# Up projection of a trunk layer: the first eight output tiles run on modulated x, and the inverse root multiplies their PSUM sets

## What was changed

For the first eight of the 44 up tiles the product is taken of x times (gain x scale), without root and shift: ACT rounds it (`xa_hi`) and DVE takes the rest (`xa_lo`). Two more columns behind the 640 carry the shift, so the second half of each product has 322 columns. Afterwards DVE multiplies each of these eight PSUM sets by the root (`scale_tile`, into `up_s`), copies the two columns to `wb`, and empties the set; ACT adds them as a bias on the way to `up_x`. The other 36 tiles take h as before, and h is made in part before and in part after the first four `scale_tile` calls. The trios on DVE move from steps 0, 1, 3 to 1, 2, 3; on PE those that were needed in steps 1 (set 1), 2 (set 3) and 4 (set 1) are needed in steps 2 (set 2), 3 (set 2) and 4 (set 1). The waits for empty sets ahead of three `first_group` calls move to just ahead of each set's first matmul.

```diff
--- before.py
+++ after.py
@@ -56,6 +56,7 @@
...
+XA = TOK + 2
@@ -95,7 +96,7 @@
...
-UP_TRIO_STEPS = (0, 1, 3, 4, 6, 7, 9)
+UP_TRIO_STEPS = (1, 2, 3, 4, 6, 7, 9)
@@ -281,7 +283,10 @@
...
-        hx_up = u("hx_up", F0, 2 * TOK, shape=[2, TOK])
+        hx_up = u("hx_up", F0 + 4 * TOK, 2 * TOK, shape=[2, TOK])
+        xa_hi = u("xa_hi", 14 * TOK, DC * XA, F32R, shape=[DC, XA])
+        xa_lo = u("xa_lo", 14 * TOK + DC * XA, DC * XA, F32R, shape=[DC, XA])
+        up_s = [u("up_s0", 12 * TOK, TOK), u("up_s1", E0 + 6424, TOK), u("up_s2", F0 + 2 * TOK, TOK), u("up_s3", F0 + 3 * TOK, TOK)]
@@ -567,7 +576,7 @@
...
-                                last = pe.matmul(ps[:, 2 * s + j, 0:HALF], w, a[:, j * HALF:(j + 1) * HALF],
+                                last = pe.matmul(ps[:, 2 * s + j, 0:HALF + j * extra], w, a[:, j * HALF:(j + 1) * HALF + j * extra],
@@ -595,6 +604,8 @@
...
+                        if k == 0:
+                            begin(L, phase, s, 0)
                         last = step(k, s)
@@ -957,17 +965,26 @@
...
-                for s in range(4):
-                    begin(L, "up", s, 0)
-                first_group(L, "up", h_part, lambda k: pe.wait_ge(h_ready, L * 2 * DC + (DC + k + 1)))
-                def up_step(i, trio=None, ada_set=0):
+                def xa(k):
+                    return xa_hi[:, k, :], xa_lo[:, k, :]
+
+                def h_there(k):
+                    pe.wait_ge(h_ready, L * 2 * DC + (DC + k + 1))
+
+                first_group(L, "up", xa, lambda k: pe.wait_ge(xa_ready, L * DC + k + 1), extra=XA - TOK)
+                def up_step(i, trio=None, ada_set=0, k_wait=None):
                     for j in range(4):
                         pe.wait_ge(set_empty[j], set_use(L, "up", j, 1) + i)
                         if trio is not None and j == ada_set:
                             ada(trio, j)
-                        product(L, "up", i * 2, j, two_blocks(j), h_part, used=(2 * j - 1) % SLOTS)
-
-                with pe.Fori(0, 3) as r:
+                        product(L, "up", i * 2, j, two_blocks(j), h_part, k_wait if j == 0 else None, used=(2 * j - 1) % SLOTS)
+
+                for j in range(4):
+                    pe.wait_ge(set_empty[j], set_use(L, "up", j, 2))
+                    product(L, "up", 2, j, two_blocks(j), xa, used=(2 * j - 1) % SLOTS, extra=XA - TOK)
+                up_step(2, late_trio(L, 2), 2, h_there)
+                up_step(3, late_trio(L, 3), 2)
+                with pe.Fori(1, 3) as r:
                     up_step(r * 3 + 1, late_trio(L, 2) + r * 2, 1)
                     up_step(r * 3 + 2, late_trio(L, 3) + r * 2, 3)
                     up_step(r * 3 + 3)
@@ -1060,6 +1077,10 @@
...
                 keep_inv_rms(L, phase, 1, k, n_inv, inv)
+                rounded_h(n, hx)
+
+            def rounded_h(n, hx):
@@ -1340,8 +1361,38 @@
...
                 keep_inv_rms(L, "gap2", 2, 0, L * NINV + 3, inv_rms)
-                next_h(L, "gap2", 1, L * 2 + 1, L * NINV + 4, hx_up, inv_up)
-
+                for c in range(DC):
+                    ac.wait_ge(x_updated, L * DC + c + 1)
+                    if c == 0:
+                        ac.activation(xa_hi[:, :, TOK:XA], mod_b[:, :, :], ACT.Copy).then_inc(xa_part, 1)
+                    for c0, m, g in REGIONS:
+                        last = ac.activation(xa_hi[:, c, c0:c0 + m], x[:, c, c0:c0 + m], ACT.Copy, scale=mod_a[:, c, g:g + 1])
+                    last.then_inc(xa_part, 1)
+                    if c == 0:
+                        keep_inv_rms(L, "gap2", 1, 1, L * NINV + 4, inv_up)
+                rounded_h(L * 2 + 1, hx_up)
+
+                def up_scaled_tile(i, j):
+
+                    ac.wait_ge(up_scaled, L * 8 + 4 * i + j + 1)
+                    if j % 2 == 0:
+                        ac.wait_ge(up_conv, L * FFC + (j // 2 + 1) + i * 2)
+                    s0 = 2 + SEQ + 2
+                    ac.activation(up_x[:, j, 2:2 + SEQ], up_s[j][:, 0:SEQ], ACT.Identity, bias=wb[:, j, 0:1])
+                    ac.activation(up_x[:, j, s0:s0 + DEC_SEQ], up_s[j][:, SAMPLE0:TOK], ACT.Identity, bias=wb[:, j, 1:2]).then_inc(up_copied, 1)
+                    ac.wait_ge(up_copied, L * (2 * FFC) + (j + 1) + i * 4)
@@ -1350,7 +1401,9 @@
...
-                        ac.wait_ge(set_full[j], set_use(L, "up", j, 1) + i)
+                        scaled = isinstance(i, int) and i < 2
+                        if not scaled:
+                            ac.wait_ge(set_full[j], set_use(L, "up", j, 1) + i)
...
-                        if j % 2 == 0:
-
-                            ac.wait_ge(up_conv, L * FFC + (q + 1) + i * 2)
-                        s0 = 2 + SEQ + 2
-                        ac.activation(up_x[:, j, 2:2 + SEQ], ps[:, 2 * j, 0:SEQ], ACT.Copy)
-                        ac.activation(up_x[:, j, s0:s0 + HALF - SAMPLE0], ps[:, 2 * j, SAMPLE0:HALF], ACT.Copy)
-                        ac.activation(up_x[:, j, s0 + HALF - SAMPLE0:s0 + DEC_SEQ], ps[:, 2 * j + 1, 0:HALF], ACT.Copy).then_inc(up_copied, 1)
-                        ac.wait_ge(up_copied, L * (2 * FFC) + (j + 1) + i * 4)
-                        ac.sem_inc(set_empty[j], 1)
+                        if scaled:
+                            up_scaled_tile(i, j)
+                        else:
+                            up_tile(i, j)
...
                 up_step(0, first=True)
-                with ac.Fori(0, 3) as r:
+                up_step(1)
+                up_step(2, keep="rows", row=ADA_TRIO, trio=(1, 0), ada_set=2)
+                up_step(3, keep="rows", row=2 * ADA_TRIO, trio=(2, 0), ada_set=2)
+                with ac.Fori(1, 3) as r:
                     up_step(r * 3 + 1, keep="rows", row=r * (2 * ADA_TRIO) + ADA_TRIO, trio=(1, r * 2), ada_set=1)
                     up_step(r * 3 + 2, keep="rows", row=r * (2 * ADA_TRIO) + 2 * ADA_TRIO, trio=(2, r * 2), ada_set=3)
                     up_step(r * 3 + 3)
...
@@ -1572,23 +1623,27 @@
...
+                    h_step(c, n, hx, inv, n > 0 and c + 2 < DC)
...
@@ -1951,8 +2006,35 @@
 
 
                 output_norms(L, "gap2", diag_up, diag_up2)
-                next_h(L, L * 2 + 1, L * NINV + 4, hx_up, inv_up)
-
+                dv.wait_ge(inv_ready, L * NINV + 3)
+                for c in range(2):
+                    update_x(c).then_inc(x_updated, 1)
+                    dv.drain()
+                for c in range(DC):
+                    if c + 2 < DC:
+                        update_x(c + 2).then_inc(x_updated, 1)
+                        dv.drain()
+                    dv.wait_ge(xa_part, L * (DC + 1) + c + 2)
+                    if c == 0:
+                        dv.tensor_tensor(xa_lo[:, :, TOK:XA], mod_b[:, :, :], xa_hi[:, :, TOK:XA], ALU.subtract)
+                    for c0, m, g in REGIONS:
+                        last = dv.scalar_tensor_tensor(out=xa_lo[:, c, c0:c0 + m], in0=x[:, c, c0:c0 + m], scalar=mod_a[:, c, g:g + 1],
+                                                       in1=xa_hi[:, c, c0:c0 + m], op0=ALU.mult, op1=ALU.subtract)
+                    last.then_inc(xa_ready, 1)
+                dv.wait_ge(inv_ready, L * NINV + 4)
+
+                def scale_tile(i, j):
+
+                    dv.wait_ge(set_full[j], set_use(L, "up", j, i + 1))
+                    if i:
+                        dv.wait_ge(up_copied, L * (2 * FFC) + 4 * (i - 1) + j + 1)
+                    dv.tensor_tensor(two(up_s[j][:, :]), halves(j), two(inv_up[:, :]), ALU.mult)
+                    dv.tensor_copy(wb[:, j, :], ps[:, 2 * j + 1, HALF:HALF + 2]).then_inc(up_scaled, 1)
+                    dv.drain()
+                    dv.sem_inc(set_empty[j], 1)
+
+                for c in range(3):
+                    h_step(c, L * 2 + 1, hx_up, inv_up)
 
                 for j in range(4):
                     dv.memset(up_x[:, j, 0:2], 0.0)
@@ -1960,6 +2042,10 @@
                     dv.memset(up_x[:, j, 2 + CONV_TOK - 2:4 + CONV_TOK], 0.0)
                 dv.drain()
                 dv.sem_inc(up_padded, 1)
+                for j in range(4):
+                    scale_tile(0, j)
+                for c in range(3, DC + 1):
+                    h_step(c, L * 2 + 1, hx_up, inv_up)
                 def up_step(i, last_step=False, trio=None, before=0):
                     for q in range(2):
                         if trio is not None and q == before:
@@ -1981,6 +2067,9 @@
                                 dv.drain()
                         last.then_inc(up_conv, 1)
                         dv.drain()
+                        if isinstance(i, int) and i == 0:
+                            scale_tile(1, 2 * q)
+                            scale_tile(1, 2 * q + 1)
                         if last_step and q == 1:
                             lo_part(4, 4)
                         dv.wait_ge(up_tanh, L * FFC + (q + 1) + i * 2)
@@ -2000,8 +2089,11 @@
                     m = n if isinstance(i, int) else n + SLOTS
```

(50 more changed lines are left out.)

## What the kernel has to compute

```python
def rmsnorm(x, g):
    y = xf * lax.rsqrt(jnp.mean(xf * xf, axis=-1, keepdims=True) + NORM_EPS)
    return y * g

x = x + g1 * rmsnorm(mix, lp['post_mix_g'])
h = rmsnorm(x, lp['pre_ffn_g']) * (1.0 + sc2) + sh2
x = x + g2 * rmsnorm(conv_ffn(h, lp), lp['post_ffn_g'])

def conv_ffn(h, lp):
    up = depthwise_conv(h @ lp['ffn_up'], lp['ffn_dw'], lp['ffn_dw_b'])
    gate, val = up[..., :D_FF], up[..., D_FF:]
    return (jax.nn.silu(gate) * val) @ lp['ffn_down']
```

## Where the time went without the edit

| What | Value |
|---|---|
| measured time, median of 3 (range) | 2486.18 us (2480.44 to 2487.48) |
| the profiled execution, its own time | 2483.3 us |
| its span in the profile | 2481.5 us, mean granted PE clock 0.969 |
| PE busy | 2320.7 us (94%) |
| DVE busy | 1730.1 us (70%) |
| POOL busy | 1423.3 us (57%) |
| ACT busy | 625.3 us (25%) |
| chain that ended last | PE 52%, DVE 19%, DVEq 16%, ACT 6%, issue 4%, DMA 2% |
| PE idle before the matmuls of `first_group` (L589), over the whole span | 35.3 us, released by DVE `h_lo` (L1587) |

### Its profile

One profiled execution on the slowest core, in us unless ns is written; L12 is line 12 of the kernel. 1 busy time (PEld: TensorE's weight loads), 2 busy tenths in 40 slices (PEclk: granted clock), 3 DMA queues, 4 the chain that ended last, 5 costly groups with the idle time before them and its releaser, 6 DMA issues.

```text
span 2481.5 us, 42480 instructions
## 1 busy us (share of the span) xinstructions
PE 2320.7 (94%) x14766; PEld 2193.7 (88%) x14766; DVE 1730.1 (70%) x2191; ACT 625.3 (25%) x1181; POOL 1423.3 (57%) x1326
## 2 busy tenths in 40 slices
PE   7998999999988999999979989999999799999996
PEld 6995569999988999999969756899999699999996
DVE  5478765545589888866684886654456888888566
ACT  1204440111032323233221244311112223223232
POOL 1568745565545666665446878355556366666552
PEclk9999999999989999999979989999999799999997
DMA  6210113333321333322212001333333133233221
GB/s 230 71 50 13 39 35 110 123 123 97 126 82 51 124 97 123 97 73 69 66 50 81 29 11 39 101 96 124 104 112 128 38 98 123 97 97 94 76 64 55
DMA packets 100389, 211.96 MB, mean 85 GB/s; under 512 B 10176, under 2 KB 17728, under 8 KB 100288
## 3 DMA queue, kind: packets, MB, share of 16 engines
q1 hardware_dynamic: 83584, 148.97, 19.9%
q10 hardware_dynamic: 16704, 61.64, 6.9%
HBM read 207.66 MB, written 2.92 MB: 85 GB/s over the span
## 4 chain that ended last, share of the span: by engine, by line
PE 52%; DVE 19%; DVEq 16%; ACT 6%; issue 4%; DMA 2%; ACTq 1%; POOL 0%; POOLq 0%; SPq 0%
PE ps L570 29%; PE ps L988 9%; DVEq L1983 4%; DVEq L1530 4%; PE ps L589 4%; DVE ada_part L1527 4%; DVEq L1981 3%; PE ps L767 2%; DVE up_y L1978 2%; PE ps L851 2%; DVE sq_sum L1452 1%; ACT up_y L1381 1%; PE ps L1007 1%; DVE x L1551 1%; DVEq L1516 1%
## 5 line engine op out<-in xcount | busy, mean ns | idle before, releaser
L499 POOL TENSOR_SCALAR w_hi<-w_raw 128x512 fp32r<-128x512 f32 x552 | 388.6, 704 | 876.3 <-PE ps L570 306.3
L503 POOL TENSOR_TENSOR w_lo<-w_raw,w_hi 128x512 fp32r<-128x512 f32 (+2 forms) x576 | 779.0, 1354 | 82.5 <-issue 13.1
L570 PE MATMUL ps<-h_hi,w_hi 128*128 128x320 f32 x2688 | 617.6, 311 | 0.8 <-POOL w_lo L503 0.8
L570 PE MATMUL ps<-h_lo,w_hi 128*128 128x320 f32 x2688 | 613.5, 309 | 0.0
L570 PE MATMUL ps<-h_hi,w_lo 128*128 128x320 f32 x2688 | 613.1, 309 | 0.0
L570 PEld LDWEIGHTS ps<-h_hi,w_hi 128*128 128x128 f32 x2688 | 449.2, 188 | 2.6 <-issue 2.2
L570 PEld LDWEIGHTS ps<-h_hi,w_lo 128*128 128x128 f32 x2688 | 450.3, 188 | 0.0
L570 PEld LDWEIGHTS ps<-h_lo,w_hi 128*128 128x128 f32 x2688 | 450.2, 188 | 0.0
L1527 DVE SCALAR_TENSOR_TENSOR ada_part<-ada_raw,cond,ada_part 128x384 f32<-128x384 f32 x448 | 363.9, 853 | 17.1
L1978 DVE SCALAR_TENSOR_TENSOR up_y<-up_x,par,up_y 128x644 f32<-128x644 f32 x176 | 222.8, 1305 | 41.4 <-ACT up_y L1381 34.2
L2001 DVE TENSOR_TENSOR a_lo<-act,a_hi 128x640 fp32r<-128x640 f32 x76 | 122.5, 1614 | 98.1 <-ACT a_hi L1401 95.3
(11 more groups left out here) (287 smaller groups left out, 3814.0 us busy)
## 6 DMA issues: line engine op xcount, KB each, us to landing
w_raw<-in_w_lin_dram SPq DMA_DIRECT2D x360, 256.0 KB, 2.6
ada_raw<-in_w_ada_dram ACTq DMA_DIRECT2D x32, 1536.0 KB, 6.7
w_raw<-in_w_merge_dram SPq DMA_DIRECT2D x144, 256.0 KB, 2.7
ada_pre<-in_w_ada_dram ACTq DMA_DIRECT2D x4, 2048.0 KB, 17.3
w_raw<-in_w_merge_dram SPq DMA_DIRECT2D x48, 128.0 KB, 2.0
pw<-in_w_pair_dram SPq DMA_DIRECT2D x8, 640.0 KB, 3.9
x<-in_x_dram ACTq DMA_DIRECT2D x8, 320.0 KB, 15.7
out_y_dram<-x SPq DMA_DIRECT2D x8, 320.0 KB, 2.2
```

The lines of the kernel that those rows point to most:

```text
L499: pool.tensor_scalar(w_hi[:, s, 0:n * P], raw, 1.0, 0.0, ALU.mult, ALU.add)
L503: last = pool.tensor_tensor(w_lo[:, s, part], w_raw[:, s, part], w_hi[:, s, part], ALU.subtract)
L570: last = pe.matmul(ps[:, 2 * s + j, 0:HALF], w, a[:, j * HALF:(j + 1) * HALF], start=(k == 0 and i == 0), stop=(k == total - 1 and i == 2))
```

## On the chip

The edit cost 1.6% of the run time.

The changed kernel takes 2523.51 us (median of 4 runs, 2521.66 to 2525.34) against 2484.64 us (median of 4, 2480.44 to 2487.48) for the kernel before on the same chip: a ratio of 1.0156, 95% interval 1.0144 to 1.0168. That is 38.9 us slower, 19.4 us a layer. The prediction was 2532 us, between 2500 and 2560.

A forecast was written before the change was run, and what follows sets the result against it. Bounds: PE's 7.71 us wait for the first `h_lo`, then DVE, 84 to 86% busy. Waits of 20 to 38 us a layer, less 5 gained, twice: 30 to 66 us lost; 2532 us expected, 2500 to 2560 in 8 of 10 cases.

The forecast's parts named there:

- The earlier start: Start of the up projection: PE starts near 748 instead of 751.8, later chunks come faster; put at 5 us gained a layer.
- Added work on DVE: Up projection: DVE computes eight chunks of `xa_lo` besides h and scales eight PSUM sets, some 16 to 20 us a layer.
- The first wait: Step 2, set 2: PE waits for the trio, which follows step 1's last scaling and gating; at least 4 us, near 10 with lag.
- Three steps with a sum in a row: Three successive steps with a trio cost DVE 33 to 35 us each, against PE's 27.6 us of matmuls a step.
- The sizes inside the sum: DVE takes 10.6 us for a pair of tiles, 13 to 14 for a trio; PE's waits total 20 to 38 us a layer.
- The strongest way to the other side: DVE keeps pace as its operations shorten while POOL is idle, no trio late: 2477 us; chance of faster 9%.

## Review

### Why the prediction was right

The main cause of the 38.9 us is that DVE has the modulation sums ("trios" of tiles) ready too late for PE: in each layer PE waits for three of them, 20.0 us in the first layer and 18.9 in the second, where it waited 0.2 us before in that stretch of the first layer, and behind each wait it works at about half pace for a while, 11.7 us more in the first layer. With these three sums cut to one chunk of eight (and the loads for them issued earlier, which alone gives 2514.3 us), the waits vanished and the time was 2466.5 us, 20 us below the kernel before.

- **The earlier start** was forecast as 748 us in place of 751.8 and is 748.01. Together with the later waits on h that are gone it was put at 5 us a layer; the kernel with shortened sums shows 6.2 us up to the down projection. Right, a little low.
- **Added work on DVE**, said to be 16 to 20 us a layer, is 19.3 us of busy time a layer by the trace: 11.5 for `xa_lo`, 7.8 for the scaling and the two columns. Right. It delays DVE by 13.0 us at the point that counts: its first sum in the up projection begins at 818.16 us, against 805.21 in a kernel that has the new order of sums and the old work.
- **The first wait**, forecast as at least 4 and near 10 us with the lag, is 7.56 us, behind the order of work that was given: the sum comes after the scaling of the last set of step 1 and the gating behind it. Two errors inside it cancel. The sum was to begin 3 us after PE ends step 1 (or some 6 us later with the lag) and take 14 us; PE ends step 1 at 806.8 us, the sum begins 11.4 us later, because DVE is behind with its own work and not because it waits for PE, and takes 10.3 us.
- **Three steps with a sum in a row** were said to be more than DVE can do in PE's time. This is borne out without any of the added work: moving only the sums of the kernel before gave 2514.8 us, 28.3 us slower, with two waits of 5.6 and 4.9 us in the first layer. Moving the sums is thus no harmless help to the change but carries a large part of its price. In the kernel before, PE takes up the sums six sets of matmuls apart (792.28 and 835.96 us, 43.7 us); in the new order they are four and three sets apart, 27.6 and 20.7 us of matmuls, while the changed kernel's sums are ready 40.7 and 32.0 us apart (at 828.5, 869.2 and 901.2 us).
- **The sizes inside the sum** were not as forecast, and that the total came so near is in part luck. The second wait was not priced: between the first sum and the second DVE has three pairs of tiles and a sum to do, by the prediction's own prices some 45 us where PE has 27.6, a wait of 17.7 us, and the three waits would be 34 to 42 us instead of the 20 to 38 said. Measured were 7.56, 7.15 and 5.28 us, 20.0 together. A sum was put at 13 to 14 us and a pair of tiles at 10.6; the first late sum took 10.3 us (its 14 long operations 9.08, against 12.82 before) while PE waited, and the three pairs of tiles behind it 8.0, 9.0 and 8.0 us. Against that, two costs were not in the prediction: DVE's wait for the next load, 5.34 and 4.21 us, worth 9.2 us of the whole time (2514.3 us with the load issued earlier), and PE's slow work behind the waits, 11.7 us in the first layer. These are not simply added: when the next sum sets PE's next wait, PE's slow work behind the first and the second wait fills time in which it would have waited anyway, and shortens that wait. No run had the one without the other.
- **The slow work behind the waits** is TensorE's clock: PE had been idle for 7.56 us, and the granted clock is 0.51 from 831 to 837 us and 1.00 from 840 to 846 (windows view; columns: window, its length, then PE, PEld, DVE, ACT, POOL busy (instructions), PE clock, DMA share, GB/s):

```profile
831.00:837.00 6.00, 6.00 (x24) 6.00 (x24) 4.11 (x6) 4.40 (x7) 2.49 (x2) 0.51 0.15 44
840.00:846.00 6.00, 6.00 (x43) 6.00 (x42) 4.33 (x5) 4.02 (x9) 3.81 (x5) 1.00 0.23 82
```

  Pairs of matmuls start 0.53 us apart in the first stretch and 0.29 us apart in the second, the two levels of 1.2 and 2.4 GHz. With the sums cut short the clock is 1.00 from 815 to 835 us, where it was 0.71. The Trainium skill, "TensorE: Matmul & The Clock Gate", section "What's actually happening", says that the array's clock is at 1.2 GHz after an idle stretch and at 2.4 GHz after busy work; the trace agrees.
- **The strongest way to the other side** was that DVE keeps pace, since its operations shorten while POOL is idle, giving 2477 us. They do shorten, but GpSimd stops only about when PE begins to wait (its last operation ends at 820.2 us, PE waits from 821.04), so this eases a wait and doesn't prevent it.

In total the prediction had 46 us of loss (2532 against 2486.2 us), and 38.9 were measured. The mechanism is the one forecast; the closeness of the sum is owed in part to errors of opposite sign.

### What to carry to other kernels

When work is moved off the start of a stage onto an engine that is 85% busy, ask which later deadline that engine also serves: here side sums for another part of the kernel, not the stage's own data, made the matrix engine wait. Moving such a side task by one step isn't free even when its engine's total is the same: compare the time from one sum to the next (buffer free, load issued and landed, sum done) with the time that the matrix engine has between the two places where it needs them. Count a wait of the matrix engine of some microseconds with the slow matmuls behind it, here 3.6 to 4.1 us on top of 5 to 8, but not twice where that slow work only fills the time up to a next wait.

### What the runs showed of the hardware

VectorE and GpSimd slow each other, and it works as a feedback that softens waits: when PE waits, GpSimd gets no free slots for weights and stops splitting them, and DVE speeds up. GpSimd's row behind the first wait, 11.78 us of idle time released by PE:

```profile
831.96 0.62 POOL L508 TENSOR_SCALAR w_hi<-w_raw 128x512 fp32r<-128x512 f32 x1 [11.78 <-PE ps L579]
```

Windows over the 14 operations of one sum; columns: window, its length, then PE, PEld, DVE, ACT, POOL busy (instructions), PE clock, DMA share, GB/s. Before:

```profile
819.90:832.70 12.80, 12.80 (x89) 12.80 (x88) 12.32 (x15) 0.00 (x0) 7.83 (x7) 1.00 0.22 65
863.20:876.30 13.10, 13.10 (x91) 13.10 (x90) 12.61 (x15) 0.00 (x0) 8.06 (x7) 1.00 0.24 76
```

After, the first and third late sum and one that is in time:

```profile
819.30:828.50 9.20, 1.75 (x12) 1.48 (x11) 8.67 (x15) 0.00 (x0) 0.89 (x1) 0.71 0.08 29
890.80:901.20 10.40, 5.13 (x35) 4.86 (x34) 9.59 (x15) 0.00 (x0) 2.73 (x3) 0.86 0.15 51
925.70:938.60 12.90, 12.90 (x91) 12.90 (x90) 12.41 (x15) 1.75 (x4) 7.88 (x8) 1.00 0.22 69
```

The same 14 operations take 9.2 us with 0.89 us of GpSimd work beside them, 10.4 with 2.73 and 12.8 to 13.1 with 7.8 to 8.1: roughly half a microsecond of DVE time for each microsecond of GpSimd's. PE and the DMA engines are also quieter in the short windows, but single operations tell them apart: in the changed kernel's trace each of the 201 long operations of the sums with no GpSimd work beside it took 0.60 to 0.62 us, the 136 beside a busy PE on average as long as the 62 beside an idle one, and those with the DMA engines over 30% busy (44) as long as those with them idle. The other way round, GpSimd's `w_lo` operation on 128x512 took a median of 1.30 us with no two-input operation of VectorE beside it (119 operations) and 1.57 us with one beside it nearly throughout (238). The Trainium skill, "SBUF — State Buffer", section "Who interferes with whom", says that these two engines share a pair of SBUF ports under an exclusive lock and that no other engines do; the direction agrees, while no run here shows the ports themselves.

What stays open: how the kernel would do with the side sums moved out of the up projection altogether, or with the two close pairs of them set apart. That wasn't tried. How the loss divides between the new order of the sums and the added work is known only roughly: the new order alone costs 28.3 us (2514.8 against 2486.6 us), and the changed kernel (2523.5 us) is 8.7 us slower than that, which is the added work less the gain of the earlier start; the product on x with the sums in their old order wasn't run.
